# Six of sixteen modulation panels summed by VectorE beside the first weight panels

### Which function is being tuned?

```python
c_act = jax.nn.silu(c)                        # c: (1, 1024)
mod = c_act @ w_ada[l] + b_ada[l]             # w_ada: (1024, 6144)
sh1, sc1, gt1, sh2, sc2, gt2 = jnp.split(mod, 6, axis=-1)
h = rms_norm(x, g_norm1) * (1.0 + sc1) + sh1  # x: (256, 1024)
proj = h @ w_in                               # queries, keys, values, gates
...                                           # two attentions, merged to o
x = x + gt1 * (merged @ w_o)
h2 = rms_norm(x, g_norm2) * (1.0 + sc2) + sh2
x = x + gt2 * ((silu(a) * up) @ w_ffn_out)    # a, up = split(h2 @ w_ffn_in)
```

### What was edited?

GpSimd keeps the first ten of its sixteen panels. The last six go to VectorE: behind each of the twelve wide splits it does half a panel, four multiply-and-add operations of 256 columns, each after the one before it (`ada3_step`). Their data comes through ScalarE's DMA queue into two buffers (`ADA3`) that lie where the attention's later data does; ScalarE issues the first two loads after VectorE's first eight panels, and each later one within its loop over the wide panels, once VectorE has summed the panel that was in the buffer. The loops over the wide panels of ScalarE and VectorE are unrolled.

```diff
@@ -45,7 +45,8 @@
 RING = 3
 PARTS = 2
 ROUND = 6
-ADA_FIRST, ADA_PANELS = 8, 24
+ADA_FIRST, ADA_POOL, ADA_PANELS = 8, 10, 24
+ADA_LATE = ADA_PANELS - ADA_FIRST - ADA_POOL
 B1_WIDE, B1_V, B1_GATES, B1_PROJ, B1_WO = 12, 5, 6, 3, 4
 FFN_PANELS = 3 * HID_PAIRS
 Q_WIDE1 = 0
@@ -191,6 +192,10 @@
         ADA2 = ARENA[:, BIAS_AT:BIAS_AT + 2 * PANEL].rearrange("p (b n) -> p b n", b=2)
         ADA_SUM = ARENA[:, SC_AT:SC_AT + 4096].rearrange("p (b n) -> p b n", b=16)
         assert ADA_FIRST * PANEL <= SC_AT
+
+        ADA3_AT = 2 * B1_WIDE * S
+        ADA3 = ARENA[:, ADA3_AT:ADA3_AT + 2 * PANEL].rearrange("p (b n) -> p b n", b=2)
+        assert ADA3_AT + 2 * PANEL <= BIAS_AT and ADA_LATE * 2 == B1_WIDE
         MOD = sb("MOD", [P, 48])
         CACT = sb("CACT", [P, 8])
         GS = sb("GS", [P, 24])
@@ -263,6 +268,7 @@
         uh_ready, ul_ready = sem("uh_ready"), sem("ul_ready")
         ada1_loaded = [sem(f"ada1_loaded{i}") for i in range(ADA_FIRST)]
         ada2_loaded = [sem(f"ada2_loaded{i}") for i in range(2)]
+        ada3_loaded, ada3_step = [sem(f"ada3_loaded{i}") for i in range(2)], sem("ada3_step")
         ada1_step, ada2_step, ada_done, ada_copied = sem("ada1_step"), sem("ada2_step"), sem("ada_done"), sem("ada_copied")
         gu_done, hid_product, hid_turned, hidh_ready = (
             sem("gu_done"), sem("hid_product"), sem("hid_turned"), sem("hidh_ready"))
@@ -415,7 +421,7 @@
                 pool.wait_ge(ada2_step, done + 3)
                 nc.gpsimd.tensor_tensor(sums4[:, r, b, :], src[:, 0, :], src[:, 1, :], ALU.add).then_inc(ada2_step, 1)
 
-            last = (ADA_PANELS - ADA_FIRST) // 2 - 1
+            last = ADA_POOL // 2 - 1
             with pool.Fori(0, last) as r:
                 for b in range(2):
                     ada_sum(r, b)
@@ -790,7 +796,8 @@
                 mm.then_inc(pv_done, 1)
 
 
-            ada_columns(bank[3], ADA_PANELS - ADA_FIRST, lambda i: (ada2_step, 4 * (i + 1))).then_inc(ada_done, 1)
+            ada_columns(bank[3], ADA_PANELS - ADA_FIRST, lambda i: (ada2_step, 4 * (i + 1)) if i < ADA_POOL else
+                        (ada3_step, KT * (i + 1 - ADA_POOL))).then_inc(ada_done, 1)
             pe.wait_ge(heads_ready, HEAD_PAIRS - NA_PAIRS)
             pe.wait_ge(wide_free, 2 + WIDE0)
             scores(0)
@@ -1327,11 +1334,25 @@
             split(1)
             fill_high(u_ready, lambda k: 2 * k + 2)
             proj2 = ARENA[:, 0:36 * S].rearrange("p (w n) -> p w n", w=B1_WIDE + B1_GATES)
-            with act.Fori(0, B1_WIDE // ROUND) as r:
+            def load_ada(d, b):
+
+                act.dma_start(ADA3[:, b, :], ada_stream[ADA_FIRST + ADA_POOL + d]).then_inc(ada3_loaded[b], 16)
+
+            def wide_round(r):
                 for i in range(ROUND):
                     split(Q_WIDE1 + i + PARTS, r)
                     act.wait_ge(panel_used, 2 * (Q_WIDE1 + ROUND * r + i + 1))
                     nc.scalar.activation(proj2[:, ROUND * r + i, :], bank[4 + i % 2][:, :], ACT.Copy).then_inc(wide_free, 1)
+                    d = ROUND // 2 * r + (i - 1) // 2
+                    if i % 2 and d + 2 < ADA_LATE:
+                        act.wait_ge(ada3_step, KT * (d + 1))
+                        load_ada(d + 2, d % 2)
+
+            act.wait_ge(ada1_step, KT * ADA_FIRST)
+            for d in range(2):
+                load_ada(d, d)
+            for r in range(B1_WIDE // ROUND):
+                wide_round(r)
             def head_root(i):
                 act.wait_ge(hss_ready, (NA_PAIRS, HEAD_PAIRS)[i])
                 cols = slice(0, 4 * NA_PAIRS) if i == 0 else slice(4 * NA_PAIRS, 4 * HEAD_PAIRS)
@@ -1346,6 +1367,7 @@
 
 
             act.wait_ge(wide_free, 2 + B1_WIDE)
+            act.wait_ge(ada3_step, KT * ADA_LATE)
             for c in range(B1_V):
                 split(Q_V + c + PARTS)
                 act.wait_ge(panel_used, 2 * (Q_V + c + 1))
@@ -1827,9 +1849,22 @@
             need(step(nc.vector.tensor_scalar(GS[:, 17:18], pk1("g_qb"), HD ** -0.5, None, ALU.mult)))
             scaled_fill(0, FILL_B1_NORM1, GS[:, 0:8], shift1)
             split(1)
-            with dve.Fori(0, B1_WIDE // ROUND) as r:
-                for i in range(ROUND):
-                    split(Q_WIDE1 + i + PARTS, r)
+            def ada_half(d, half):
+
+                if half == 0:
+                    dve.wait_ge(ada3_loaded[d % 2], 16 * (d // 2 + 1))
+                out, src = ADA_SUM[:, ADA_POOL + d, :], tiles(ADA3[:, d % 2, :], KT)
+                for k in range(half * KT // 2, (half + 1) * KT // 2):
+                    if k == 0:
+                        ins = nc.vector.tensor_tensor(out, src[:, k, :], CACT[:, k:k + 1].to_broadcast([P, S]), ALU.mult)
+                    else:
+                        dve.wait_ge(ada3_step, KT * d + k)
+                        ins = nc.vector.scalar_tensor_tensor(out, src[:, k, :], CACT[:, k:k + 1], out, ALU.mult, ALU.add)
+                    ins.then_inc(ada3_step, 1)
+
+            for j in range(B1_WIDE):
+                split(Q_WIDE1 + j + PARTS)
+                ada_half(j // 2, j % 2)
 
             def head_reciprocal(i):
                 dve.wait_ge(hrms_ready, i + 1)
```

### What does the profiler show before the change?

One profiled execution on the slowest core, in us unless ns is written; L12 is line 12 of the kernel. 1 busy time (PEld: TensorE's weight loads), 2 busy tenths in 40 slices (PEclk: granted clock), 3 DMA queues, 4 the chain that ended last, 5 costly groups with the idle time before them and its releaser, 6 DMA issues. The chain is left out here.

```text
span 2629.7 us, 40200 instructions
## 1 busy us (share of the span) xinstructions
PE 2433.1 (93%) x15200; PEld 2190.1 (83%) x15200; DVE 1513.2 (58%) x1933; ACT 1094.4 (42%) x1521; POOL 321.3 (12%) x156
## 2 busy tenths in 40 slices
PE   4997989999999978898999999999977988999998
PEld 4995778878889878888998887888976987999887
DVE  6556355555558784554356555557977473345555
ACT  2442244444455424323345445445532622244544
POOL 2996000000000120011000000000022020100000
PEclk8996589999999988998899999999987998989999
DMA  7663025545544312111145554554521310125553
GB/s 321 253 216 121 0 97 177 183 174 192 189 162 163 141 61 85 65 39 58 68 162 194 185 183 174 182 188 146 186 83 51 122 40 33 65 101 189 180 188 136
DMA packets 50698, 364.92 MB, mean 139 GB/s; under 512 B 5760, under 2 KB 5760, under 8 KB 6656
## 3 DMA queue, kind: packets, MB, share of 16 engines
q1 hardware_dynamic: 47664, 342.23, 36.4%
q0 software_dynamic: 2896, 20.78, 2.1%
HBM read 361.94 MB, written 1.05 MB: 138 GB/s over the span
## 5 line engine op out<-in xcount | busy, mean ns | idle before, releaser
L1212 ACT ACTIVATE HI<-ring 128x1024 fp32r<-128x1024 f32 x630 | 649.1, 1054 | 894.9 <-PE bank L499 454.9
L1665 DVE TENSOR_TENSOR LO<-ring,HI 128x1024 fp32r<-128x1024 f32 x318 | 389.0, 1225 | 369.8 <-ACT HI L1212 369.5
L1671 DVE TENSOR_TENSOR LO<-ring,HI 128x2048 fp32r<-128x2048 f32 x139 | 345.6, 2487 | 284.9 <-ACT HI L1212 284.8
L497 PE MATMUL bank<-UH,HI 128*128 128x256 f32 x1568 | 466.3, 297 | 2.3 <-DVE LO L1671 2.3
L498 PE MATMUL bank<-UL,HI 128*128 128x256 f32 x1568 | 455.5, 291 | 0.0
L499 PE MATMUL bank<-UH,LO 128*128 128x256 f32 x1568 | 454.7, 290 | 0.0
L531 PE MATMUL bank<-HI,UH 128*128 128x512 f32 x896 | 349.5, 390 | 7.1 <-DVE LO L1671 4.9
L533 PE MATMUL bank<-HI,UL 128*128 128x512 f32 x896 | 348.7, 389 | 0.0
L532 PE MATMUL bank<-LO,UH 128*128 128x512 f32 x896 | 348.7, 389 | 0.0
L497 PEld LDWEIGHTS bank<-UH,HI 128*128 128x128 f32 x1568 | 314.4, 201 | 7.6 <-issue 3.9
L498 PEld LDWEIGHTS bank<-UL,HI 128*128 128x128 f32 x1568 | 313.8, 200 | 0.5 <-issue 0.5
(11 more groups left out here) (311 smaller groups left out, 4005.0 us busy)
## 6 DMA issues: line engine op xcount, KB each, us to landing
ring<-in_w_stream SPq DMA_DIRECT2D x315, 1024.0 KB, 4.8
ARENA<-in_ada_stream POOLq DMA_DIRECT2D x16, 1024.0 KB, 5.7
ARENA<-in_ada_stream SPq DMA_DIRECT2D x8, 1024.0 KB, 15.3
ARENA<-in_na_bias POOLq DMA_DIRECT2D x2, 1024.0 KB, 5.4
ARENA<-in_ropes POOLq DMA_DIRECT2D x1, 1088.0 KB, 12.9
H<-in_x_tok SPq DMA_DIRECT2D x1, 1024.0 KB, 5.1
out_tok<-SQ SPq DMA_DIRECT2D x4, 256.0 KB, 2.2
CON<-in_consts SPq DMA_DIRECT2D x1, 832.0 KB, 6.6
```

Source lines behind the costliest of these rows:

```text
L497: nc.tensor.matmul(out, lh, rh, start=start, stop=False, **kw)
L1212: nc.scalar.activation(HI[:, q % PARTS, at], ring[:, q % RING, at], ACT.Copy).then_inc(hi_ready, 1)
L1665: nc.vector.tensor_tensor(LO[:, q % PARTS, at], ring[:, q % RING, at], HI[:, q % PARTS, at].bitcast(F32), ALU.subtract).then_inc(lo_ready, 1)
L1671: nc.vector.tensor_tensor(LO[:, q % PARTS, :], ring[:, q % RING, :], HI[:, q % PARTS, :].bitcast(F32), ALU.subtract).then_inc(lo_ready, 2)
```

### How fast was the old version?

| what | value |
|---|---|
| median of 3 runs (lowest, highest) | 2631.82 us (2631.05, 2637.62) |
| profiled execution, its span | 2631.35 us, 2629.7 us |
| mean granted TensorE clock, share of full speed | 0.931 |
| TensorE, matmul busy | 2433.1 us, 93% |
| VectorE busy | 1513.2 us, 58% |
| ScalarE busy | 1094.4 us, 42% |
| GpSimd busy | 321.3 us, 12% |
| GpSimd's sums of the sixteen panels, start of the first, end of the last | 48.34 us, 239.82 us |
| 43 to 131 us: TensorE / VectorE / GpSimd busy | 84.48 / 50.05 / 76.03 us |
| 175 to 232 us: TensorE / VectorE / GpSimd busy | 47.07 / 50.09 / 52.23 us |

### What did the forecast say?

The prediction took TensorE to pace the wide panels before the change, and VectorE's turns with GpSimd to starve it after. Its terms were 2631.8 + 55 - 14 = 2673 us; it predicted 2672 us, between 2646 and 2690.

### Did it help?

The kernel now needs 0.58% more time.

The changed kernel takes 2654.68 us (median of 6 runs, 2652.51 to 2657.49); the kernel before, by now with six runs instead of three, 2638.65 us (2631.05 to 2642.81). The ratio is 1.0058, with a 95% interval of 1.0045 to 1.0071: 16 us slower.

The account below looks back on a forecast made before the run.

Parts of the forecast that it names:

- TensorE sets the pace of the wide panels, and the idle time of VectorE would take 48 operations at 0.40 us.: In the wide panels VectorE idles about 4 us before every second split; the added operations alone need 1.6 us a panel.
- The two engines take turns instruction by instruction, 10 to 11.5 us per wide panel.: In the wide panels VectorE's operations alternate with GpSimd's instructions while GpSimd works: 10 to 11.5 us a panel, from 6.2.
- Eleven panels at about 5 us more, 55 us.: Wide panels slowed by turns with GpSimd lose some 55 us in all, and TensorE starves.
- ScalarE's wait for the sums adds to it.: In the wide panels, ScalarE's wait for VectorE's sums before a reload adds to the time per panel; no size given.
- Both waits at the far end, 8.7 us for rotations and 5.6 us for GpSimd's last sum, go: about 14 us back.: At the stage's far end, both TensorE waits vanish because GpSimd finishes near 170 us, ahead of the gate panels: 14 us.

### Why the direction was right and the size was not

The main cause of the measured outcome: a small operation of VectorE that has two inputs in SBUF waits until the running instruction of GpSimd has ended and then lets the next one pass, so the sums' multiply-and-add operations took 1396 ns in the mean (0.48 to 3.83 us) where they take 484 ns without GpSimd's instructions. The twelve wide panels became VectorE's to pace, at 23 us for two instead of 12.3: 42.0 us lost, against 24.3 us gained because GpSimd's work no longer reaches the rotations and the scores. With GpSimd's instructions cut to slivers (2 columns of every 256) and all else of the change in place, two panels took 11.6 us in the mean and the kernel 2601.66 us.

The prediction was 2672 us, 40 us slower, within 2646 to 2690 us; measured were 2654.68 us, 16 us slower. The time itself came as near as 17 us partly by luck: the median of before had risen by 6.8 us, to 2638.65 us, with three more runs. Point by point:

- *TensorE sets the pace of the wide panels, and the idle time of VectorE would take 48 operations at 0.40 us.* Borne out: without GpSimd's instructions TensorE was busy for 68.08 of 68.3 us with the 48 operations, 0.48 us each, beside it.
- *The two engines take turns instruction by instruction, 10 to 11.5 us per wide panel.* Borne out: 11.5 us in the steady stretch. The Trainium skill has a rule that bears on this in "SBUF — State Buffer", section "Who interferes with whom": a VectorE instruction with two inputs in SBUF contends with a GpSimd instruction that reads SBUF, the contention is an exclusive lock, and the order of issue decides who is blocked. This trace agrees (four operations 8.68 us beside GpSimd, 2.04 us without), and shows it for the multiply-and-add with a scalar too.
- *Eleven panels at about 5 us more, 55 us.* Mis-sized, too large by 13 us: from the kernel with the six panels left out to the changed kernel the time rises by 42.0 us, and the last wide split ends 43.3 us later (171.1 instead of 127.8 us). The 5 us a panel hold for the steady stretch, not for all eleven: the first two panels took 21.3 us, and the last, behind GpSimd's last sum at 163.6 us, 4.5 us. And the 12.3 us for two panels of before, from one execution, are about 13.6 us in two others.
- *ScalarE's wait for the sums adds to it.* It made VectorE idle 2.6 to 2.9 us in two panels, but moving it a panel later left the time where it was (2655.52 us).
- *Both waits at the far end, 8.7 us for rotations and 5.6 us for GpSimd's last sum, go: about 14 us back.* This is the step that failed. Both waits went, but the gain was far larger: with the six panels left out and nothing else changed the kernel was 24.3 us faster. The gain was taken from the two waits of TensorE in one execution, and that one is among the quicker ones: in two others of the same kernel the two waits came to 22.5 and 22.6 us instead of 14.3, and the scores began at 249.7 and 249.6 us instead of 240.9. Beside the waits, TensorE has its higher clock for longer: in the kernel before it did the 64 columns of the sums over the partitions in 12.80 and 1.01 us at a granted clock of 0.50, in the changed kernel in 9.18 us at 0.75 in the mean, 4.6 us less.

Cost and gain measured apart close the account: -24.3 us with the six panels left out, +42.0 us from there to the changed kernel, together +17.7 us, where 16.0 us were measured. The sum of the prediction was +55 - 14: both terms erred towards slower, the loss, right in its mechanism, by 13 us and the gain by 10 us. What stays open is what the gain holds beside the waits and the 4.6 us of the clock, and how the part of the loss that is left when one long operation takes the place of four (20 us, from 2612.68 to 2632.74 us) divides between waiting VectorE and delayed GpSimd.

### What carries over to other kernels?

Before work goes from GpSimd to VectorE to run beside what GpSimd keeps, count VectorE's instructions that have two inputs in SBUF, and price each at up to one instruction of GpSimd, not at its own duration (here ten of them, two of these splits, took 23.0 us beside eight instructions of GpSimd); idle time of VectorE that would hold them by their own duration does not show that there is room. The Trainium skill's "Perfetto Trace Analysis", section "Optimizing Scalar/DVE Operations", warns that moving operations between these two might not help, and this case is an instance, with 42.0 us lost. When a wait is to be taken away, look also at TensorE's clock behind it, and at more than one execution.

### What was not expected of the hardware?

One program with the same inputs settled into different rhythms of VectorE's splits and GpSimd's instructions: two wide panels of the kernel before took 12.3 us in one execution and about 13.6 us in two others, the scores began at 240.9, 249.7 and 249.6 us, and the times were 2631.35, 2639.29 and 2643.03 us. Where the two hardly met, with GpSimd's instructions cut to slivers, four runs lay within 6 us (2600.28 to 2606.03), against 16 us for fourteen of the kernel before (2628.02 to 2644.03). But the changed kernel, which meets GpSimd at every panel, also stayed within 5 us in six runs, and the kernel before with six panels left out within 4 us in four (2609.97 to 2613.47); why one program falls into several rhythms and another into one, and whether the rhythm goes with the chip, was not tried.
